# Split first input, placed loads and a two-pass last down projection in a trunk-layer kernel on eight cores

## What was changed

Tile 0's input is issued as two halves of the contraction, the first one ahead of weight chunk 0; the first four matmuls wait for the first half only. The sample input and chunks 1 to 4 are issued after the memsets, chunk 1 first. The consts, setup, residual (`xf`) and tile 1 input (`x1`) units have places in one list; `x1` was at the gate unit of slice 12. Four entries of the `dn1` row of `WRITTEN` differ (the other rows are the same numbers written out). Tile 7's second down projection runs in two passes over the weights: pair 0 with the sample rows, then pair 1. The last norm's statistics are taken by pair, with SMP first. The merge's tables and estimates differ too.

```diff
-"dn1": (1, 2, 3)          # repeated over 11 chunks
+    "dn1": (1, 2, 3, 3, 3, 2, 3, 2, 3, 1, 2),
...
+PLACED = ((30, ('consts',)), (100, ('setup',)), (219, ('xf', 0)), (219, ('x1',)))
...
-        return [("dn", f, t, i) for i in range(4 * (21 + dn_pairs(f, t)))]
+        return [("dn", f, t, i) for i in range(4 * (21 + dn_pairs(f, t)) if (f, t) != (2, LAST) else 8 * NFC + 4)]
...
         if p < 0:
-            units[100:100] = [("setup",)]
-            units[30:30] = [("consts",)]
-        units += ([("xf", after)] if after < 2 else []) + dn(1, after)
+            units += dn(1, after)
+            for at, u in sorted(PLACED, reverse=True):
+                units[at:at] = [u]
+        else:
+            units += ([("xf", after)] if after < 2 else []) + dn(1, after)
...
-        for t in (before, SMP) if before == LAST else (before,):
-            units += [("lna", 3, t)] + [(v, 3, t, b) for b in range(blocks(t)) for v in ("lng", "lnb")]
+        for t in (SMP, before) if before == LAST else (before,):
+            for pr in range(pairs(t)) if t == LAST else (None,):
+                units += [("lna", 3, t) + (() if pr is None else (pr,))] + [(v, 3, t, b) for b in (range(blocks(t)) if pr is None else (2 * pr, 2 * pr + 1)) for v in ("lng", "lnb")]
...
+def dn_steps(f, t, i):
+
+    if (f, t) == (2, LAST):
+        first = 4 * NFC + 4
+        steps = [(0, i, (t, 0)), (1, i - 4, (SMP, 0))] if i < first else [(0, i - first, (t, 1))]
+    else:
+        steps = [(pr, i - 4 * pr, dn_part(f, t, pr)) for pr in range(dn_pairs(f, t))]
+    last = len(steps) - 1
+    return [(pr, lin, v, vp, pr == last) for pr, lin, (v, vp) in steps if 0 <= lin < 4 * NFC]
...
-    "norm": (0, 0.05, 0.1, 0.15, 0.4, 0.3, 0.2, 0.3, 0),
-    "head": (0.4, 0, 0.15, 0.2, 0.2, 0.4, 0.05, 0.4, 0.1),
-    "gate": (0, 0.3, 0, 0, 0, 0, 0.3, 0, 0.4),
-    "smp": (0.05, 0.3, 0, 0.4, 0, 0.05, 0.15, 0.2, 0.15),
-    "mem": (0.15, 0.1, 0.3, 0.3, 0.05, 0.3, 0.1, 0.05, 0),
+    "norm": (0, 0.1, 0.1, 0.15, 0.4, 0.3, 0.2, 0.3, 0),
+    "head": (0.4, 0.05, 0.15, 0.2, 0.2, 0.4, 0.05, 0.4, 0.1),
+    "gate": (0, 0.4, 0.4, 0.1, 0, 0, 0.3, 0, 0.4),
+    "smp": (0.3, 0.3, 0.3, 0.4, 0, 0.05, 0.15, 0.2, 0),
+    "mem": (0.1, 0.1, 0.4, 0.3, 0.05, 0.3, 0.4, 0.05, 0),
...
-            self.done[("sio", u[1])] = self.at(("sic", u[1])) + 3.0
+            self.done[("sio", u[1])] = self.at(("sic", u[1])) + 9.0
...
-    clock.done[("xT", ORDER[0])] = 16.5
-    clock.done[("xT", SMP)] = 18.0
-    clock.dma = 7.0
+    clock.done[("xT", ORDER[0])] = 13.0
+    clock.done[("xT", SMP)] = 17.0
+    clock.dma = 7.5
...
-                        if f == 1:
+                        if f == 1 and (t, fc, part) == (ORDER[0], 0, "g") and step < 2:
+                            pe.wait_ge("xTa")
+                        elif f == 1:
                             pe.wait_ge("xT", t)
...
-                    if unit == ("gu", 1, 0, 12, "g", 0):
+                    if kind == "x1":
                         load_x(1)
...
+            e.dma_start(out=xb[0][:, 0:4, :], in_=xpT[0][:, 0:4, :]).then_inc(*M.landed("xca", ("xTa",)))
             load_weights(0)
-            load_x(0)
-            load_x(SMP)
-            for i in range(1, NSLOT):
-                load_weights(i)
+            e.dma_start(out=xb[0][:, 4:8, :], in_=xpT[0][:, 4:8, :]).then_inc(*M.landed("xc0", ("xT", 0)))
...
             e.memset(vS[:, 0:8, :, 128:129], 1.0).then_inc(*M.inc("sample_p", ("pool_init",)))
+            load_weights(1)
+            load_x(SMP)
+            for i in range(2, NSLOT):
+                load_weights(i)
             walk(order, mid, dense)
```

More of the change, by code:

```diff
@@ L44 @@
 MIX = (0, 1, 2, 3, 4, 5, 6, 7)
-WRITTEN = {"gu1": (1, 2, 3), "dn1": (1, 2, 3), "win": (1, 2, 3), "wout": (1, 2, 3), "wq": (1, 2, 3), "wo": (1, 2, 3), "gu2": (1, 2), "dn2": (1, 2), "wk": (9,), "wv": (9,)}
+WRITTEN = {
+    "gu1": (1, 2, 3, 1, 2, 3, 1, 2, 3, 1, 2, 3, 1, 2, 3, 1, 2, 3, 1, 2, 3, 1),
+    "dn1": (1, 2, 3, 3, 3, 2, 3, 2, 3, 1, 2),
+    "win": (1, 2, 3, 1, 2, 3, 1, 2, 3, 1),
+    "wout": (1, 2, 3, 1),
+    "wq": (1, 2, 3, 1),
+    "wo": (1, 2, 3, 1),
+    "gu2": (1, 2, 1, 2, 1, 2, 1, 2, 1, 2, 1, 2, 1, 2, 1, 2, 1, 2, 1, 2, 1, 2),
+    "dn2": (1, 2, 1, 2, 1, 2, 1, 2, 1, 2, 1),
+    "wk": (9,), "wv": (9,),
+}
 def written(w, j):
@@ L331, in work_of @@
         return Work([("y", u[1] - 2)])
-    if k in ("consts", "setup", "xf"):
+    if k == "setup":
+        return Work([("constants",)], 0.0, [("DVE", 3.0, None)])
+    if k in ("consts", "x1", "xf"):
         return Work()
@@ L362, in work_of @@
             deps.append(("gain", f, t))
[L363 to L366, removed]
+        for pr, lin, v, vp, last in dn_steps(f, t, i):
+            if True:
                 q, fc = lin // NFC, lin % NFC
-                v, vp = dn_part(f, t, pr)
                 if v == SMP:
@@ L375, in work_of @@
                     acquire.append(("dn%d" % f, lin // 8))
-                release += lin % 8 == 7 and pr == last
+                release += lin % 8 == 7 and last
                 if fc == NFC - 1:
@@ L380, in work_of @@
     if k == "lna":
-        _, gi, t = u
+        gi, t = u[1:3]
         last = {0: ("bns", 1, t, pairs(t) - 1), 3: ("bns", 2, t, pairs(t) - 1), 1: ("bns", "wout", t, pairs(t) - 1), 2: ("bns", "wo", t, pairs(t) - 1)}[gi]
-        return Work([last], 0.0, [("DVE", 0.2 * blocks(t) + 0.2, None), ("POOL", POW, ("lnr", gi, t))])
+        if len(u) > 3:
+            last = ("bns", 2, t, u[3])
+        return Work([last], 0.0, [("DVE", 0.2 * blocks(t) + 0.2, None), ("POOL", POW, ("lnr",) + u[1:])])
     if k == "lng":
         _, gi, t, b = u
-        return Work([("lnr", gi, t)] + ([("gainS", gi)] if t == SMP and gi in (1, 2) else []), 0.0, [("DVE", 1.3, u)])
+        return Work([("lnr", gi, t) + ((b // 2,) if (gi, t) == (3, LAST) else ())] + ([("gainS", gi)] if t == SMP and gi in (1, 2) else []), 0.0, [("DVE", 1.3, u)])
     if k == "lnb":
@@ L625, in follow @@
     def follow(self, u, end):
[L627 to L630, removed]
+        if u[0] == "consts":
+            self.done[("constants",)] = self.other(end, 1.5) + 8.0
         elif u[0] == "wk_":
@@ L636, in follow @@
             self.other(end, 0.25)
-        elif u[0] == "gu" and u[1:] == (1, 0, 12, "g", 0):
+        elif u[0] == "x1":
             self.done[("xT", 1)] = max(end + 12.0, self.other(end, 2.0))
@@ L950, in xn_of, with norm_blocks @@
             return xn[f][n % 2], (xn_freed[f][n - 2] if n >= 2 else None)
+        def norm_blocks(unit):
+            return list(range(blocks(unit[2]))) if len(unit) < 4 else [2 * unit[3], 2 * unit[3] + 1]
         def norm_set(gi, t):
@@ L1093, in dense @@
                         _, f, t, u = unit
-                        for pr in range(dn_pairs(f, t)):
-                            if 0 <= u - 4 * pr < 4 * NFC:
-                                down(unit, f, t, u - 4 * pr, pr)
+                        for step in dn_steps(f, t, u):
+                            down(unit, f, t, *step)
                     elif kind == "lnc":
@@ L1116, in gate_up_sample, with down @@
                 op.then_inc(*M.inc(name[0] + "_s", *names))
-            def down(unit, f, t, lin, pr):
+            def down(unit, f, t, pr, lin, v, vp, last):
                 q, fc = lin // NFC, lin % NFC
-                v, vp = dn_part(f, t, pr)
                 h = hT if v < SMP else hS1 if f == 1 else hS2
@@ L1135, in down @@
                     names.append(("dn", f, v, q, vp))
-                if lin % 8 == 7 and pr == dn_pairs(f, t) - 1:
+                if lin % 8 == 7 and last:
                     names.append(done_with(unit, i))
@@ L1660, in norm_stats @@
             def norm_stats(unit, key):
[L1661 to L1665, removed]
+                gi, t = unit[1:3]
+                f, blks = norm_set(gi, t), norm_blocks(unit)
+                dve.wait_ge("bns", f, *key, blks[-1] // 2)
+                for b in blks:
                     op = e.bn_aggr(out=mv[f][:, b, :], in_=st6[f][:, b, :, :].rearrange("p a s -> p (a s)"))
-                op.then_inc(*M.inc("norm_v%d" % f, ("bna", gi, t)))
-                dve.wait_ge("bna", gi, t)
-                e.tensor_scalar(out=rs[f][:, 0:NB], in0=mv[f][:, 0:NB, 1], scalar1=EPS_DN, scalar2=None, op0=ALU.add).then_inc(*M.inc("norm_v%d" % f, ("lnv", gi, t)))
+                op.then_inc(*M.inc("norm_v%d" % f, ("bna", *unit[1:])))
+                dve.wait_ge("bna", *unit[1:])
+                bs = slice(blks[0], blks[-1] + 1)
+                e.tensor_scalar(out=rs[f][:, bs], in0=mv[f][:, bs, 1], scalar1=EPS_DN, scalar2=None, op0=ALU.add).then_inc(*M.inc("norm_v%d" % f, ("lnv", *unit[1:])))
             def norm_of(unit):
@@ L1678, in norm_centre @@
                 f, x, gain = norm_of(unit)
-                dve.wait_ge("lnr", gi, t)
+                dve.wait_ge("lnr", gi, t, *((b // 2,) if (gi, t) == (3, LAST) else ()))
```

(8 more changed lines are left out.)

## What the kernel has to compute

```python
def trunk_layer(x, k_past, v_past, mem_k, mem_v, layer_idx, p):
    x = post_norm(x, swiglu_half(x, p['ffn1_w_gu'], p['ffn1_w_down']), p['ln1_g'], p['ln1_b'])
    z = x @ p['w_in']                      # q, k, v, gu, gv
    ...                                    # differential attention and spatial gating
    x = post_norm(x, mix, p['ln2_g'], p['ln2_b'])
    x = post_norm(x, cross_attention(x, mem_k, mem_v, p['cross_wq'], p['cross_wo']), p['ln3_g'], p['ln3_b'])
    x = post_norm(x, swiglu_half(x, p['ffn2_w_gu'], p['ffn2_w_down']), p['ln4_g'], p['ln4_b'])
    return x, k, v, v_rows

def swiglu_half(x, w_gu, w_down):
    gate, up = jnp.split(x @ w_gu, 2, axis=-1)
    return 0.5 * ((jax.nn.silu(gate) * up) @ w_down)
```

## Where the time went without the edit

| | value |
|---|---|
| time, median of 3 runs | 3243.51 us (3238.0 to 3244.09) |
| profiled execution, its own time | 3246.67 us |
| profiled execution, span of the slowest core (core 3) | 3245.1 us |
| spans of the eight cores | 3208.7 to 3245.1 us |
| TensorE busy | 3073.8 us, 95% |
| VectorE, ScalarE, GpSimd busy | 51%, 32%, 8% |
| DMA, mean over the span | 179 GB/s, 579.68 MB |
| matmul rows of gate and up, L1085, psa | 841.5 us, 3480 matmuls of 128x512 |
| matmul rows of down, L1130, psa | 531.5 us, 3432 matmuls of 128x256 |

### One profiled run, no edit

How to read it: one execution, slowest core, us unless ns; L and a number is a source line. 1 busy time by engine, 2 the same in 40 slices (tenths; PEclk the granted TensorE clock), 3 DMA queues, 4 the chain that set the end, 5 groups by cost and what they waited for, 6 DMA issues and landing times.

```text
span 3245.1 us, 62786 instructions; the slowest of 8 cores (3208.7 to 3245.1 us)
## 1 busy us (share of the span) xinstructions
PE 3073.8 (95%) x23380; PEld 1963.2 (60%) x23380; DVE 1661.8 (51%) x3413; ACT 1045.1 (32%) x1584; POOL 255.6 (8%) x411
## 2 busy tenths in 40 slices
PE   7897788999999999999999999999999999989996
PEld 3564565475656656575765766556665657546755
DVE  3244534556444645437447664466644464455653
ACT  1024223422145232552243331542314422563210
POOL 1011101110000000000012011010100000000000
PEclk9999989999999999999999999999999999999998
DMA  9996888899897654447588997777845464525643
GB/s 166 200 184 139 174 202 179 173 198 240 207 224 177 185 184 146 146 122 229 157 203 191 237 225 202 202 167 216 204 153 156 131 214 153 154 70 181 205 144 104
DMA packets 178607, 579.68 MB, mean 179 GB/s; under 512 B 21250, under 2 KB 34692, under 8 KB 172936
## 3 DMA queue, kind: packets, MB, share of 16 engines
q1 hardware_dynamic: 131976, 439.59, 41.8%
q0 software_dynamic: 46336, 136.08, 27.2%
HBM read 624.22 MB, written 87.43 MB: 219 GB/s over the span
## 4 chain that ended last, share of the span: by engine, by line
PE 82%; DMA 12%; DVE 2%; ACT 2%; issue 2%; SPq 1%; POOL 0%; DVEq 0%; POOLq 0%; ACTq 0%
PE psa L1085 22%; PE psa L1130 11%; PE psd L1085 11%; PE pso L1178 5%; PE psd L1130 5%; PE pso L1166 4%; PE pss L1166 4%; PE pso L1321 4%; PE pss L1178 3%; PE pss L1302 2%; PE pso L1085 2%; PE pso L1130 2%; DMA sb_ring<-w_gu 1%; PE pso L1345 1%; DMA scr_gu<-sb_ring 1%
## 5 line engine op out<-in xcount | busy, mean ns | idle before, releaser
L1085 PE MATMUL psa<-sb_xb,sb_ring 128*128 128x512 bf16 x3480 | 841.5, 380 | 17.9 <-DMA sb_xb<-xpT 17.7
L1130 PE MATMUL psa<-sb_ring,sb_hT 128*128 128x256 bf16 x3432 | 531.5, 274 | 10.7 <-DVE sb_r L1652 4.4
L1085 PEld LDWEIGHTS psa<-sb_xb,sb_ring 128*128 128x128 bf16 x3480 | 324.3, 98 | 354.7 <-issue 27.7
L1085 PE MATMUL psd<-sb_xb,sb_ring 128*128 128x512 bf16 x1824 | 456.5, 384 | 8.8 <-DVE sb_sg L1699 4.6
L1130 PEld LDWEIGHTS psa<-sb_ring,sb_hT 128*128 128x128 bf16 x3432 | 332.6, 98 | 53.9 <-issue 12.8
L1130 PE MATMUL psd<-sb_ring,sb_hT 128*128 128x256 bf16 x1628 | 305.9, 273 | 0.0
L1085 PEld LDWEIGHTS psd<-sb_xb,sb_ring 128*128 128x128 bf16 x1824 | 171.5, 99 | 191.6 <-issue 21.6
L1489 ACT ACTIVATE sb_sg<-psa 128x512 f32<-128x512 f32 x217 | 129.4, 597 | 450.4 <-PE psa L1085 447.4
L1699 DVE SCALAR_TENSOR_TENSOR sb_sg<-sb_sg,psa 128x512 f32<-128x512 f32 x217 | 148.8, 686 | 244.7 <-ACT sb_sg L1489 244.4
L1704 DVE TENSOR_TENSOR sb_hT<-psa,sb_sg 128x512 bf16<-128x512 f32 x218 | 150.0, 688 | 124.2 <-PE psa L1085 123.1
L1489 ACT ACTIVATE sb_sg<-psd 128x512 f32<-128x512 f32 x118 | 70.7, 599 | 405.9 <-PE psd L1085 405.9
(11 more groups left out here) (366 smaller groups left out, 3939.5 us busy)
## 6 DMA issues: line engine op xcount, KB each, us to landing
sb_ring<-scr_gu SPq DMA_DIRECT2D x276, 512.0 KB, 4.4
sb_ring<-scr_dn SPq DMA_DIRECT2D x139, 512.0 KB, 4.3
sb_ring<-w_gu POOLq DMA_DIRECT2D x76, 512.0 KB, 8.3
sb_gb<-lng SPq DMA_DIRECT2D x32, 1024.0 KB, 8.1
sb_ring<-scr_win SPq DMA_DIRECT2D x61, 512.0 KB, 5.2
scr_gu<-sb_ring SPq DMA_DIRECT2D x44, 512.0 KB, 6.5
sb_ring<-w_dn POOLq DMA_DIRECT2D x37, 512.0 KB, 8.6
sb_r<-xp SPq DMA_DIRECT2D x32, 512.0 KB, 8.5
```

Source lines behind the costliest of these rows:

```text
L1085: op = e.matmul(acc["gu"][:, 0:T], lhsT=s[:, c:c + 128], rhs=src[:, kc, 0:T], start=kc == 0, stop=kc == KC - 1)
L1130: op = e.matmul(acc[pr][:, b % 2 * 256:b % 2 * 256 + 256], lhsT=h[:, fc, b * 128:(b + 1) * 128], rhs=s[:, lin % 8 * 256:lin % 8 * 256 + 25 ...
```

## A guess before measuring

TensorE is busy 95% of the span, so the change can pay only where TensorE stands still. Head 2, first down projection 0, end 10, stalls minus 2: 10 us less, 3233.5 us, range 3222 to 3244.

## On the chip

Run time stayed within half a per cent, down by 0.44%.

| | before | after |
|---|---|---|
| median time | 3243.51 us | 3231.65 us |
| ratio of undisturbed executions | | 0.9956, 95% interval 0.9942 to 0.9971 |
| profiled span, slowest core | 3245.1 us (core 3) | 3225.1 us (core 7) |
| TensorE busy | 3073.8 us | 3073.8 us |
| DMA, whole span | 579.68 MB | 585.45 MB |

The ratio means 14.3 us less (0.0044 of 3243.5), between 9.4 and 18.8. The spans of the eight cores went from 3208.7 to 3245.1 us to 3193.2 to 3225.1 us; within one kernel they scatter by more than the whole gain, so spans alone say little. Positions measured inside a core's own trace say more.

What follows compares the result with a forecast made beforehand.

Steps and rivals of the forecast that it cites:

- The end: Normalising behind the last matmul: only two of five blocks stay there, three blocks less being 7.7 us; counted as 10 us gained.
- Stalls on eleven more weight chunks: Second pass of the last down projection: five ring slots hide most of the chunks' landing time; 2 us of stalls counted.
- The head: Kernel start: tile 0's input split in halves, first sample group estimated 2 to 3 us earlier; 2 us counted as gained.
- List entries and priorities: Other list entries and priorities, besides tile 1's input: said to move little, with no term of their own in the sum.
- The first down projection: Tile 1's input competes with the residual there, against fewer weight copies in tile 0; counted 0, with 4 us either way.

## Review

### Why the prediction was right, and where it was not

The main cause of the measured 14.3 us is the end of the kernel: from the start of the last matmul to the end of the span it takes 14.3 us where it took 26.2, on every core, and it does so as well when the end's part of the change is put into the old kernel alone (ratio 0.9973, interval 0.9949 to 0.9997). With all but the end the ratio is 0.999, interval 0.9974 to 1.0006. The forecast of 3233.5 us, 10 us less, rested on the right place, and 10 lies within the measured 9.4 to 18.8. But its terms were not all right, and that their sum came so near is in part luck.

- **The end, forecast as 10 us less: 11.9 us.** The forecast let pair 0 and the sample block be ready in a first pass, so that two blocks and not five stand behind the last matmul. The trace shows that, with one leftover operation of a third block; and the second pass is needed for it, as statistics split by pair without it leave five blocks there and the end 1.1 us longer. Along the path that the forecast counted, to SyncE past the last store, the gain is 9.0 us (22.5 to 13.5 us after the last matmul's start). The other 2.9 us it did not see: the old kernel did not end with its stores. GpSimd's closing takes 9.8 us from its last power, and the sample block's power was issued only after four blocks had been normalised, so the span ended 3.7 us behind SyncE's point, and in the changed kernel 0.8 us behind it. With that power moved to the front, in the old kernel and with nothing else changed, the end falls from 26.2 to 21.4 us: 1.3 us because the normalising closes up, 3.5 us because SyncE and no longer GpSimd ends the span. The other 7.1 us, from 21.4 to 14.3, come with the second pass and the split.
- **Stalls on eleven more weight chunks, forecast as 2 us: none.** From the last gate and up matmul to the last matmul it is 48.6 us with one pass or two, but for one core of the changed kernel that waits 0.3 us for a chunk and takes 49.1. The median chunk landed in 4.5 us instead of 3.5, and the five slots of the weight ring hid it.
- **The head, forecast as 2 us earlier at the first sample matmul: this step failed.** The first matmul does start 4.3 us earlier, with half of the input. The first sample matmul starts 2.1 us later than before (21.8 against 19.7 us) with only the head's loads changed, since its own input now stands behind a weight chunk; the forecast saw that queue and still counted a gain. With the sample input ahead of that chunk it starts at 17.9 us. The Trainium skill, page DMA: Bandwidth & Descriptors, section Two DMAs through the same engine are not ordered, says that descriptors in one queue of an engine start in order; the 3.9 us between the two orders of issue agree with that. By the first down matmul the head's loads alone have cost 3.2 us (124.6 against 121.4).
- **List entries and priorities, forecast to move little: they give back 2.7 us.** TensorE's stall while VectorE does the setup is 2.4 us instead of 4.5, as two more groups find an accumulator, and on half of the cores the clock no longer falls behind it, worth another 1.7 us there. That nearly cancels the head's loss: the first down matmul starts at 121.9 us against 121.4. Putting tile 1's input back amid gate and up changes that by 0.2 us, so its place is worth nothing either way.
- **The first down projection, forecast as 0 with 4 us either way: held.** From its first matmul to tile 1's first gate it takes 58.7 us after and 60.5 before (medians of cores 0 to 3). The waits for the residual, on which the forecast hung this term, give almost none of it: 8.3 us a core against 8.5, where the forecast had read one wait of 5.3 us alone. What gives the rest no run isolates.

So one step failed badly and three fell short: the head's loads cost 3.2 us by the first down matmul where 2 were counted as gained, and against that the merge gave back 2.7 us, the first down projection 1.9 and the end 3.9 more than the 8 that were counted with its stalls. The misses went opposite ways, which is the luck in the sum. Read by positions, the parts add up to 13.3 us: 0.5 lost up to the first down matmul, 1.9 gained in the down projection, 11.9 at the end. What the remaining parts of the change are worth over the whole kernel, beyond the end, stays open between 8.4 us gained and 1.9 us lost: from core to core the last matmul starts between 12.3 us earlier and 7.7 us later than before in the two profiled executions, a scatter larger than the effect.

### What to carry to other kernels

Behind the last matmul, count what each engine still has to do until it has closed, not only the chain that the data takes: here a 0.55 us power, issued late on an engine that was idle 92% of the time, held the span for 3.5 us, and moving it cost nothing. A second pass over weights buys an early finish for part of the rows for as long as loads keep ahead of the matmuls. When a first load is split so that work can start sooner, look at the second thing the engine needs; the gain ends there. And a stall can cost more than its length: here the granted clock fell with one, on every core when it lasted 4.5 us and on half of them when it lasted 2.4, and there the fall cost 1.7 us.

### What the runs showed of the hardware

GpSimd's closing record ends 9.1 us after the end of its last operation, in all nine kernels run here and on every core: it takes 9.65 us behind a power of 0.55 us, 9.79 us behind one of 0.70 us and 10.22 us behind two together; SyncE's takes 7 ns. With eighteen 512 KB loads in 51 us instead of nine in 59, the median time to landing was 4.5 us instead of 3.5, at 232 GB/s (DMA engines 67.5% busy), and one core of eight waited 0.3 us. With 4.5 us of TensorE idling the granted clock fell from 2.4 to 1.2 GHz on all eight cores, with 2.4 us on four of eight; where it fell in the second case, it cost 1.7 us.
